# Six modulation chunks summed by rows on VectorE instead of multiplied on TensorE

## The edit

Six modulation chunks (the last two pairs of layer 0 and the first of layer 1) are stored transposed, output channel on the partitions and the 1024 inputs along the free axis. They are streamed alternately with the dense chunks of the layer 0 projections, and VectorE makes each output by one `tensor_tensor_reduce` of 1024 elements: four per chunk (two halves of 128 channels, two condition vectors), two of them ahead of each of twelve dense jobs. The two condition vectors, copied to all partitions (1 MB), are a new input, loaded after the twelfth chunk and passed through Silu on ScalarE. The attention of layer 0 keeps five pairs beside it; its products, copies and turns of the other three pairs are gone. Semaphores that were one each are merged into families (`"ones_set"` becomes `("set", "ones")`), which changes no wait's meaning.

```diff
+ROW_PAIRS, ROWS_FROM = 3, 4
...
+        ROW_JUNK, COND_ROWS = flat(proj(BZ, 2)), proj(CZ, 4).rearrange("p (v a) b -> p v (a b)", v=2)
...
+        class RowPair(AdaPair):
+
+
+
+            def __init__(self, l, i, cs, sums):
+                self.l, self.i, self.cs, self.sums = l, i, cs, sums
+                for c in cs:
+                    c.used = ("dve_step", "ada_chunk", c.i)
+
+            def part(self, n, t, v):
+                c, h = self.cs[n], 1 - n if self.i < 4 else n
+                w = c.raw[:, t * D:(t + 1) * D]
+
+                def dve(e):
+                    junk = ("dve_step", "junk", c.i, t)
+                    for point in due(e, c.loaded, ("cond_by_act", "rows"), row_room, None if v else last_junk[0]):
+                        e.wait_ge(*point)
+                    if not v:
+                        last_junk[0] = junk
+                    at = 4 * h + 2 * t + v
+                    nc.vector.tensor_tensor_reduce(w if v else ROW_JUNK, w, COND_ROWS[:, v, :], 1.0, 0.0, ALU.mult, ALU.add,
+                                                   accum_out=self.sums[:, at:at + 1]).then_inc(
+                        *(raises(c.used if t else ("dve_step", "row", c.i)) if v else raises(junk)))
+
+                stage(f"ada{c.i}").dve = dve
+
+            def add_bias(self):
+                l, i = self.l, self.i
+
+                def dve(e):
+                    for point in due(e, self.cs[1].used, ("x0_loaded", 0)):
+                        e.wait_ge(*point)
+                    if i < 4:
+                        bias = vec("b_ada", 24 * l, 24).rearrange("p (h j) -> p h j", h=3)[:, 0:2, 2 * i:2 * i + 2]
+                        bias = bias.unsqueeze(3).broadcast_to([P, 2, 2, 2])
+                        made = MOD[:, l].rearrange("p (h j) v -> p h j v", h=3)[:, 0:2, 2 * i:2 * i + 2, :]
+                        x = self.sums.rearrange("p (h j v) -> p h j v", h=2, v=2)
+                    else:
+                        at = 16 + 4 * (i - 4)
+                        bias = spread(vec("b_ada", 24 * l + at, 4), 4, 2)
+                        made, x = MOD[:, l, at:at + 4], self.sums.rearrange("p (j v) -> p j v", v=2)
+                    nc.vector.tensor_tensor(made, x, bias, ALU.add).then_inc(*raises(("shift_made", l, i)))
+                    if i < 4:
+                        for point in due(e, ("shift_made", l, i)):
+                            e.wait_ge(*point)
+                        nc.vector.scalar_tensor_tensor(
+                            GAIN[:, l, :, 2 * i:2 * i + 2].rearrange("p v k -> p k v"),
+                            MOD[:, l, KD + 2 * i:KD + 2 * i + 2, :], 1.0, spread(vec("g_norm", KD * l + 2 * i, 2), 2, 2),
+                            ALU.add, ALU.mult).then_inc(*raises(("gain_made", l, i)))
+
+                stage(f"ada_bias{l}_{i}").dve = dve
...
-            def __init__(self, pairs, ring, after):
-                self.pairs, self.ring, self.steps = pairs, ring, 2 * len(pairs) + 1
+            def __init__(self, pairs, ring, after, split_at):
+                self.pairs, self.ring, self.steps = pairs, ring, split_at + 1
                 self.after = after
 
             def take_step(self, n):
@@ -600,19 +656,19 @@
                 pass
 
             def pe_step(self, e, n):
-                if n % 2 == 0 and n > 0:
+                if n % 2 == 0 and 0 < n <= 2 * len(self.pairs):
                     self.pairs[n // 2 - 1].turn(e)
                 if n < 2 * len(self.pairs):
                     self.pairs[n // 2].multiply(e, n % 2)
 
             def step(self, e, who, n):
                 if who == "dve":
-                    if n % 2 == 0 and n > 0:
+                    if n % 2 == 0 and 0 < n <= 2 * len(self.pairs):
                         self.pairs[n // 2 - 1].add_bias(e)
-                    if n % 2:
+                    if n % 2 and n < 2 * len(self.pairs):
                         self.pairs[n // 2].copy_rows(e)
                 split = split_hi if who == "act" else split_lo
-                if n == self.steps - 3:
+                if n == self.steps - 1:
...
+        def silu_rows(e):
+            for point in due(e, ("cond_rows_loaded",)):
+                e.wait_ge(*point)
+            other_table()
+            nc.scalar.activation(COND_ROWS, COND_ROWS, ACT.Silu).then_inc(*raises(("cond_by_act", "rows")))
+
         for l in range(2):
             n = T
             if l == 0:
                 nm = start(pairs)
             else:
                 nm = HalvesNorm(l, wo, gain_made)
-            pr = projections(l, nm.block, early + take(IN - len(early)))
+            in_chunks, row_chunks = early, []
+            for i in range(len(early), IN):
+                if l == 0 and ROWS_FROM <= i < ROWS_FROM + 2 * ROW_PAIRS:
+                    row_chunks += take(1, False)
+                in_chunks = in_chunks + take(1)
+            pr = projections(l, nm.block, in_chunks)
             pr.product.limit = len(split_list)
             if l == 0:
                 nm.first, early = pr.product, []
-                ada = [take(2, False) for _ in range(ADA // 2 + 1)] + [take(1, False)]
+                ada = [take(2, False) for _ in range(ADA // 2 + 1 - ROW_PAIRS)] + [take(1, False)]
                 wo_chunks = take(1)
                 ada[-1] += take(1, False)
                 wo_chunks += take(OUT - 1)
+                summed = [RowPair(int(i > 1), 4 + i if i < 2 else i - 2, row_chunks[2 * i:2 * i + 2], ROW_SUMS[:, i, :])
+                          for i in range(ROW_PAIRS)]
+                row_parts = iter([(p, n, t, v) for p in summed for n in range(2) for t in range(2) for v in range(2)])
+                row_room = [c.used for c in pairs[2].cs]
+                last_junk = [None]
+
+                def rows(n):
+                    for _ in range(n):
+                        p, *at = next(row_parts)
+                        p.part(*at)
+                        if at == [1, 1, 1]:
+                            p.add_bias()
...
+                for at in (BZ, CZ, CO):
+                    pr.in_room[at] = summed[-1].cs[1].used
+                stage("cond_rows").act = silu_rows
                 for name in ("cv_0", "cv_1", "cv_2", "cv_3"):
                     pr.emptied(name)
                 pr.give_gates()
                 rc.log_forget()
+                rows(2)
                 pr.emptied("keys")
                 job("ck_0")
                 rc.cumulate()
                 hn.square("k")
+                rows(2)
                 job("ck_1")
                 rc.running_maxima()
                 hn.scale("k")
+                rows(2)
                 job("q_0")
                 rc.turn_keys()
                 rc.carry_maxima()
                 rc.weigh_keys(0)
+                rows(2)
                 job("q_1")
                 rc.row_maxima()
                 rc.update(0)
                 rc.weigh_keys(1)
+                rows(2)
                 job("q_2")
                 rc.token_maxima()
                 rc.update(1)
                 rc.weigh_keys(2)
+                rows(2)
                 job("q_3")
+                rows(2)
                 job("cq_0")
                 rc.update(2)
                 hn.rotate_keys()
+                rows(2)
                 job("cq_1")
...
+                if l == 0 and b < 2:
+                    rows(2)
                 job(next(left))
...
-                beside_pairs = [AdaPair(0, 4 + i, ada[i], room[i]) for i in range(2)]
-                beside_pairs += [AdaPair(1, i, ada[2 + i], room[i % 2]) for i in range(ADA // 2)]
-                mod = AdaBeside(beside_pairs, PBANK, wo_chunks[0])
-                for p in beside_pairs:
+                beside_pairs = [AdaPair(1, ROW_PAIRS - 2 + i, cs, room[i % 2]) for i, cs in enumerate(ada)]
+                mod = AdaBeside(beside_pairs, PBANK, wo_chunks[0], 14)
...
                 if c.i == 11:
+                    for point in due(sp, row_room):
+                        sp.wait_ge(*point)
+                    sp.dma_start(COND_ROWS, cond_rows).then_inc(*raises(("cond_rows_loaded",), 16))
                     sp.dma_start(WST[:], w_s[0]).then_inc(*raises(("w_s_loaded", 0), 16))
                     sp.dma_start(BS[:], b_s).then_inc(*raises(("b_s_loaded",), 16))
...
-            s += [both[:1], h[:1], both[1:], ada[pairs[2:6]], h[1:], ada[pairs[6:8]], w_in, ada[pairs[8:]],
-                  later[:-1], w_out[:1], later[-1:], w_out[1:]]
+            n = 2 * ROW_PAIRS
+            apart = np.concatenate([ada[pairs[8:]], later[:n - 4]])
+            rows = apart.reshape(n, P, KD, 2, P).transpose(0, 4, 3, 2, 1).reshape(n, P, -1)
+            mixed = [c[i:i + 1] for i in range(n) for c in (rows, w_in[ROWS_FROM - 2:])]
+            later = later[n - 4:]
+            s += [both[:1], h[:1], both[1:], ada[pairs[2:6]], h[1:], ada[pairs[6:8]], w_in[:ROWS_FROM - 2], *mixed,
+                  w_in[ROWS_FROM - 2 + n:], later[:-1], w_out[:1], later[-1:], w_out[1:]]
...
```

(66 more changed lines are left out.)

## The computation

```python
def first_block(x, c, ctx, c_ctx, w_ada, b_ada, g_norm, w_in, w_s, b_s, g_q, g_k, b_gates, g_head, w_out,
...
    silu_c = jax.nn.silu(c)
    silu_cc = jax.nn.silu(c_ctx)
    for l in range(DEPTH):
        mod_lat = silu_c @ w_ada[l] + b_ada[l]
        mod_ctx = silu_cc @ w_ada[l] + b_ada[l]
        x, ctx = _layer(x, ctx, mod_lat, mod_ctx, tabs, g_norm[l], w_in[l], w_s[l], b_s[l], g_q[l], g_k[l],
                        b_gates[l], g_head[l], w_out[l], with_ctx_out=(l < DEPTH - 1))
    return _rms_norm(x, g_final)
```

## Where the time went without the edit

| what | value |
|---|---|
| median of 3 runs | 1074.93 us (1074.66 to 1074.93) |
| profiled execution, its own time | 1075.35 us |
| its span in the profile | 1072.7 us |
| TensorE matmul busy | 1064.1 us (99%) |
| VectorE busy | 721.6 us (67%) |
| ScalarE busy | 574.9 us (54%) |
| HBM read | 164.35 MB, 154 GB/s over the span |
| granted TensorE clock, mean | 0.999 |

### Profiler output for the unedited kernel

How to read it: one execution, slowest core, us unless ns; L and a number is a source line. 1 busy time by engine, 2 the same in 40 slices (tenths; PEclk the granted TensorE clock), 3 DMA queues, 4 the chain that set the end, 5 groups by cost and what they waited for, 6 DMA issues and landing times.

```text
span 1072.7 us, 19921 instructions
## 1 busy us (share of the span) xinstructions
PE 1064.1 (99%) x8092; PEld 949.9 (89%) x8092; DVE 721.6 (67%) x1230; ACT 574.9 (54%) x977; POOL 141.2 (13%) x166
## 2 busy tenths in 40 slices
PE   9999999999999999999999999999999999999998
PEld 7887878656898999799999999999998799999997
DVE  5665566387554878778875676666677776766674
ACT  4532676544444567866565554444574555545454
POOL 0000010253200001632531000000023410000000
PEclk9999999999999999999999999999999999999999
DMA  9732121286613442057444364555543334555641
GB/s 382 319 137 66 75 79 40 93 289 213 232 41 119 141 145 80 6 193 236 148 168 158 119 236 161 194 186 170 198 155 103 134 119 153 202 201 177 211 178 39
DMA packets 25386, 168.77 MB, mean 157 GB/s; under 512 B 3280, under 2 KB 3536, under 8 KB 5456
## 3 DMA queue, kind: packets, MB, share of 16 engines
q1 hardware_dynamic: 25152, 167.25, 44.1%
q10 hardware_dynamic: 144, 0.26, 0.1%
HBM read 164.35 MB, written 1.05 MB: 154 GB/s over the span
## 4 chain that ended last, share of the span: by engine, by line
PE 96%; DVE 2%; ACT 2%; issue 0%; DVEq 0%; ACTq 0%
PE bank L437 26%; PE bank L438 25%; PE bank L439 25%; PE bank L1550 2%; PE bank L494 2%; PE bank L1714 2%; PE bank L1704 2%; PE bank L1694 1%; PE bank L1577 1%; PE bank L1568 1%; PE bank L446 1%; PE bank L2363 1%; PE bank L1395 1%; DVE wlo L415 1%; ACT TILE L1753 1%; PE bank L1688 1%
## 5 line engine op out<-in xcount | busy, mean ns | idle before, releaser
L437 PE MATMUL bank<-OPH,whi 128*128 128x256 f32 (+1 forms) x1716 | 519.7, 303 | 0.3
L439 PE MATMUL bank<-OPH,wlo 128*128 128x256 f32 (+1 forms) x1716 | 511.2, 298 | 0.0
L438 PE MATMUL bank<-OPL,whi 128*128 128x256 f32 (+1 forms) x1716 | 511.2, 298 | 0.0
L415 DVE TENSOR_TENSOR wlo<-raw,whi 128x1024 fp32r<-128x1024 f32 (+1 forms) x255 | 304.0, 1234 | 101.4 <-ACT whi L400 101.3
L437 PEld LDWEIGHTS bank<-OPH,whi 128*128 128x128 f32 x1716 | 328.0, 191 | 17.3 <-issue 5.2
L438 PEld LDWEIGHTS bank<-OPL,whi 128*128 128x128 f32 x1716 | 328.2, 191 | 10.0 <-issue 1.2
L439 PEld LDWEIGHTS bank<-OPH,wlo 128*128 128x128 f32 x1716 | 328.0, 191 | 9.8
L400 ACT ACTIVATE whi<-raw 128x1024 fp32r<-128x1024 f32 (+1 forms) x255 | 254.9, 1050 | 74.2 <-PE bank L439 71.9
L437 PE MATMUL bank<-whi,OPH 128*128 128x256 f32 (+2 forms) x272 | 93.8, 345 | 0.2 <-DVE OPL L717 0.2
L438 PE MATMUL bank<-wlo,OPH 128*128 128x256 f32 (+2 forms) x272 | 91.1, 335 | 0.0
L439 PE MATMUL bank<-whi,OPL 128*128 128x256 f32 (+2 forms) x272 | 91.1, 335 | 0.0
(11 more groups left out here) (291 smaller groups left out, 1132.6 us busy)
## 6 DMA issues: line engine op xcount, KB each, us to landing
raw<-in_stream SPq DMA_DIRECT2D x143, 1024.0 KB, 4.9
PROJ<-in_stream SPq DMA_DIRECT2D x5, 1024.0 KB, 18.4
raw<-in_stream SPq DMA_DIRECT2D x4, 1056.0 KB, 8.6
PROJ<-PROJ SPq DMA_DIRECT2D x32, 64.0 KB, 3.9
FIRST<-in_first SPq DMA_DIRECT2D x1, 1248.0 KB, 5.9
C<-in_con SPq DMA_DIRECT2D x1, 1157.5 KB, 7.2
FIRST<-in_first SPq DMA_DIRECT2D x1, 1024.0 KB, 8.0
WST<-in_w_s SPq DMA_DIRECT2D x2, 256.0 KB, 7.3
```

What stands on the lines that cost most here:

```text
L415: nc.vector.tensor_tensor(c.w[1][:, part], c.raw[:, part], c.w[0][:, part].bitcast(F32), ALU.subtract).then_inc(*raises(c.lo[h]))
L437: nc.tensor.matmul(out, w[0], x[0], start=start, stop=False, skip_group_check=skip)
L438: nc.tensor.matmul(out, w[0], x[1], start=False, stop=False, skip_group_check=skip)
L439: return nc.tensor.matmul(out, w[1], x[0], start=False, stop=stop, skip_group_check=skip)
```

## Timing with the edit

Run time went up by 2.7%.

The kernel became slower: 1103.76 us median of four runs, against 1074.93 before, a ratio of 1.0266 with a 95% interval of 1.0249 to 1.0284. The forecast was 1079.0 us; the direction was right and the size far off.

What follows compares the result with a forecast made beforehand. TensorE, busy 99% of the span, was taken as the bound. Attention -5.5, head of ScalarE +4.5, VectorE's lateness +3 and ring +2 were summed to +4 us, so 1079 us, range 1068 to 1088.

Steps and rivals of the forecast that it cites:

- the term for the ring: Layer 0 projections: row chunks hold slots of the ring of three, so a dense chunk may come late, 1 to 3 us.
- The head of ScalarE's program: ScalarE awaits the condition rows and takes their Silu before emptying the four token banks; TensorE idles 4 to 5 us.
- VectorE's lateness by the sums: 24 sums on VectorE, about 30 us, make it late by 2 to 4 us before about 83 us.
- The reason given: VectorE has little room before about 83 us, where the recurrence and the weight splits fill it.
- The attention: Six chunks and three turns leave layer 0's last attention steps, 7.3 us of TensorE, of which 5.5 us counted as gained.
- one step in four: Layer 0's last attention steps: every fourth waits on a 1.46 us exponential; a chunk taken there only lengthens that wait.

## Afterwards

### Why the prediction was wrong

**The main cause.** The row chunks and the dense chunks share a ring of three buffers, and each dense chunk's load waits for VectorE's last sum over the row chunk that held its slot. A dense chunk is split by ScalarE and VectorE and then feeds two jobs of TensorE. Load (4.9 us), split, part of the recurrence and four sums (4.5 us) became one loop, 17.9 us for two dense jobs in the round from 89.2 to 107.0 us, where TensorE had needed 12.9; five rounds took 93.7 us in place of 73.4. ScalarE stood 29.7 us in total at five splits in a row, for chunks that had not landed. With the row chunks not loaded, and every sum still made in full, the kernel took 1079.9 us in place of 1103.8; with the sums only moved, so that each slot is freed one dense job sooner, it took 1087.3.

**The step that failed: the term for the ring.** The prediction saw that a dense chunk might come late because row chunks hold slots, and put 1 to 3 us on it, as if it happened once. It happened at five splits in a row, 3.1 to 8.4 us each on ScalarE, and taking the row chunks out of the ring gave back 23.9 us. It could have been sized. A load of 1 MB takes 4.9 us from issue to landing by the page of before:

```profile
raw<-in_stream SPq DMA_DIRECT2D x143, 1024.0 KB, 4.9
```

Set in line with the splits, the sums and the recurrence between two releases, it was to be compared with TensorE's time for two jobs.

**TensorE's clock was left out.** The prediction counted idle time only. The changed kernel's TensorE ran at a granted 0.58 from 54.4 to 60 us and at 0.52 from 134 to 140, at or near the lower of its two levels, right after standing idle; before the change the clock was at 1.00 throughout these projections. Of the 32.5 us by which the attention started later, 21.4 were idle, and the other 11.1 mostly this: 936 matmuls, against 935 before, kept TensorE busy for 168.4 us in place of 157.0. Behind the wait of 5.2 us the lag grew to 7.6 us before the clock was back. The Trainium skill, "TensorE: Matmul & The Clock Gate", Part 1, says that the throttled state is the default and that activity releases it. By that rule long waits are paid for a second time, and the trace agrees: 0.58 behind the 5.2 us wait, 1.00 again from 60 us.

**The head of ScalarE's program was right in mechanism and nearly in size.** ScalarE was to wait for the condition rows and take their Silu before it empties the banks that TensorE needs next. Forecast were condition rows near 50 us, a restart of TensorE near 54 and 4 to 5 us idle; measured were 52.1, 54.55 and 5.2. But it could not be added to the rest: with the Silu left out alone the kernel gained 2.7 us, as ScalarE's waits for chunks grew from 30.8 to 40.0 us, and with the row chunks not loaded either, leaving the Silu out gained 6.0.

**VectorE's lateness by the sums, put at 2 to 4 us, was not far off as a cost of its own, but not as part of the loop.** The sum costs what the prediction took from a tensor_tensor of that size, 1.23 us: the trace has 1.22, plus 0.08 for reading out the accumulator, which overlaps. With no slot hanging on them, shortening the sums to 16 elements saved 2.9 us, at most: TensorE's wait at the head was 1.6 us shorter in that run too, and only a wait of 1.8 us for the recurrence is shown to go with the sums. As part of the loop the same 4.5 us a round mattered much more: with slots held and short sums the kernel took 1084.1 us in place of 1103.8, and TensorE's five kinds of waits for VectorE in the changed kernel came to 16.2 us. The reason given, that VectorE had little room before about 83 us, was read too strictly: in the kernel before it was busy 23.1 of the 33 us from 50 to 83.

**The attention gave 3.5 us, not 5.5.** Six modulation chunks and three turns left it, 7.3 us of TensorE. The prediction let one step in four give nothing; in fact the exponential bounds more of the last steps: TensorE waited 2.8 us in four waits for it, against 0.7 us in three before, and 0.9 us behind the split of the next weights.

**In-order engines spread a late chunk.** ScalarE stood 4.5 us for the chunk that it split at 73.76, and VectorE 6.2 us for its half, at 74.95. Only after that VectorE came to the recurrence's row maxima, at 78.70 us, with TensorE waiting 3.3 us for them, although they read no weight chunk. The Trainium skill, "TensorE: Matmul & The Clock Gate", section "Architectural detail: the array is 16× 32×32, not 1× 128×128", under "Engine queue depths", says that ScalarE and VectorE take their instructions strictly in order. The trace agrees: VectorE ran nothing from 68.8 us to that split.

### What to carry to other kernels

When a new consumer takes buffers from a ring that feeds the critical engine, write down the loop from one release of a slot to the next (load, preparation, all in-order work up to the release) and compare it with the critical engine's time for what a slot feeds. Here 17.9 against 12.9 us in one round showed it, and each of three changes (row chunks not loaded, short sums, sums moved) that brought its 17.8 us from split to split down to between 14.2 and 15.6 recovered over half of the loss, so the savings of such changes don't add. If long-held data must share the ring, let each buffer go in one go and early rather than in portions spread over the jobs: that alone took the kernel from 1103.8 to 1087.3 us.

### What the runs showed of the hardware that was not expected

A tensor_tensor_reduce over 128 x 1024 elements of fp32 runs as two instructions on VectorE: a custom one of 1.22 us and an accumulator read of 0.08 us. With its output and one input in the same buffer it took the same 1.22 us. And TensorE's wait of 5.2 us at the first dense job was followed by matmuls at about half of the clock from 54.55 to shortly before 59.5. Over these matmuls the lag behind the kernel before grew from 5.4 to 7.6 us, so the wait cost more than its own length. With the row chunks not loaded, leaving out the Silu that caused this wait (5.3 us there) gave back 6.0 us; the 0.7 us between the two lies within the spread of the runs and shows nothing more.
